# Sample attention with cached keys: from four 32-row strips and two sequences in flight to full-width matmuls and one

## The edit

The scores and the value product of a sequence no longer go to four 32-row strips. The block-diagonal query tile becomes 128 columns wide for each head pair (zeros outside that pair's 32), and four matmuls of 128 output rows accumulate into the whole bank. The value product takes all 128 probability columns against all 512 value columns: five accumulating matmuls of 128x512, of which the diagonal blocks are used. The scaled result is therefore 128x512 and takes four transposes, and eight copies of 64x16 bring it to qT, where two copies of 64x64 did. One sequence less is in flight: keys of q + 1 are transposed ahead of the transposes of q's probabilities, and scores of q + 1 follow q's value matmuls. The small transposed piece of the probabilities lies in bank 5 and no longer in bank 7.

```diff
--- before.py
+++ after.py
@@ -214,9 +214,9 @@
         PTs = at("PTs", [P, 5, P], A(138.5))
         sbias = at("sbias", [P, NK], A(126))
         Ss = at("Ss", [P, NK], X(0))
-        atts = at("atts", [P, P], X(3))
+        atts = at("atts", [P, DA], X(3))
         v16 = at("v16", [DEC, 2, DA], X(5))
-        qblk = at("qblk", [P, 2, HP, 2 * DEC], X(9))
+        qblk = at("qblk", [P, 2, 640], X(9))
 
         U = at("U", [P, HP, NP_TOK + 2], A(90))
         Us = at("Us", [P, HP, SEQS, DEC + 2], A(106.25))
@@ -406,7 +406,7 @@
                                  ).then_inc(s[f"v_in{q % 2}"], 16)
                     sp.dma_start(v16[:, q % 2, :], new_v_sample[0, q].rearrange("t h d -> t (h d)")
                                  ).then_inc(s[f"v_in{q % 2}"], 16)
-                sp.wait_ge(s["ks_at"], 2 * SEQS)
+                sp.wait_ge(s["ks_at"], H * SEQS)
 
             for u, halves in enumerate(ada_units):
                 wait(sp, s["unit_used"], u - 3)
@@ -631,7 +631,7 @@
                                           ).then_inc(s["qz_ok"], 1)
 
 
-            pool.wait_ge(s["ks_at"], 2 * SEQS)
+            pool.wait_ge(s["ks_at"], H * SEQS)
             pool.dma_start(st_in[:], state_conv[0].rearrange("s j c -> (s j) c")).then_inc(s["prev_in"], 16)
             pool.wait_ge(s["newc_sb"], 1)
             pool.dma_start(new_conv_sample[0].rearrange("s j c -> (s j) c"), newc[0:16, :]
@@ -838,25 +838,19 @@
                 nc.scalar.copy(kcT[:, 0:2, :], bank(0, 2).rearrange("p (m c) -> p m c", m=2)
                                ).then_inc(s["k_trc"], 1)
 
-            def old_exp(q):
+            old_keys_half(0)
+            for q in range(SEQS):
                 act.wait_ge(s["ks_sb"], q + 1)
                 wait(act, s["ks_pt"], q)
                 nc.scalar.activation(Ps[:], Ss[:], ACT.Exp, bias=negmax[:, 64 + q:65 + q],
                                      accum_out=rowsum[:, 64 + q:65 + q]).then_inc(s["ks_p"], 1)
-
-            old_keys_half(0)
-            old_keys_half(1)
-            old_exp(0)
-            for q in range(SEQS):
                 act.wait_ge(s["ks_pt"], q + 1)
                 wait(act, s["ks_pv"], q)
                 nc.scalar.copy(PTs[:, 0:4, :], ps[:, 6, :].rearrange("p (j c) -> p j c", c=P)
                                ).then_inc(s["ks_ptc"], 1)
-                nc.scalar.copy(PTs[0:DEC, 4, :], ps[0:DEC, 7, P:2 * P]).then_inc(s["ks_ptc"], 1)
+                nc.scalar.copy(PTs[0:DEC, 4, :], ps[0:DEC, 5, P:2 * P]).then_inc(s["ks_ptc"], 1)
                 if q + 1 < SEQS:
-                    old_exp(q + 1)
-                if q + 2 < SEQS:
-                    old_keys_half(q + 2)
+                    old_keys_half(q + 1)
 
 
             for m in range(HP):
@@ -1159,14 +1153,14 @@
             att_cols(NA // 2 - 1)
 
 
-            link(V.memset(qblk[:], 0.0))
+            link(V.memset(qblk[:, :, :], 0.0))
             dve.wait_ge(s["sb_in"], 16 * H)
 
             def queries(q):
                 wait(dve, s["ks_sc"], q - 1)
-                qv = qblk[:, q % 2]
-                V.tensor_copy(qv[0:HD, :, 0:DEC], qT[0:HD, :, NP_TOK + q * DEC:NP_TOK + (q + 1) * DEC]).then_inc(s["qb"], 1)
-                V.tensor_copy(qv[HD:P, :, DEC:2 * DEC], qT[HD:P, :, NP_TOK + q * DEC:NP_TOK + (q + 1) * DEC]
+                qv = qblk[:, q % 2, :].rearrange("p (a b) -> p a b", b=160)
+                V.tensor_copy(qv[0:HD, 0:HP, 0:DEC], qT[0:HD, :, NP_TOK + q * DEC:NP_TOK + (q + 1) * DEC]).then_inc(s["qb"], 1)
+                V.tensor_copy(qv[HD:P, 0:HP, DEC:2 * DEC], qT[HD:P, :, NP_TOK + q * DEC:NP_TOK + (q + 1) * DEC]
                               ).then_inc(s["qb"], 1)
 
             def old_keys_rest(q):
@@ -1177,12 +1171,17 @@
 
             def sample_cols(q):
                 dve.wait_ge(s["ks_att"], q + 1)
-                for h_ in range(2):
-                    rows = slice(HD * h_, HD * h_ + HD)
-                    got = ps[rows, 6, 0:P].rearrange("p (m h t) -> p m h t", m=HP, h=2)[:, :, h_, :]
-                    V.tensor_copy(qT[rows, :, NP_TOK + q * DEC:NP_TOK + (q + 1) * DEC], got).then_inc(s["ks_at"], 1)
-
-            def old_masked(q):
+                for h in range(H):
+                    m, rows = h // 2, slice(HD * (h % 2), HD * (h % 2) + HD)
+                    c = m * P + h * DEC
+                    V.tensor_copy(qT[rows, m, NP_TOK + q * DEC:NP_TOK + (q + 1) * DEC], ps[rows, 6, c:c + DEC]
+                                  ).then_inc(s["ks_at"], 1)
+
+            queries(0)
+            old_keys_rest(0)
+            for q in range(SEQS):
+                if q + 1 < SEQS:
+                    queries(q + 1)
                 dve.wait_ge(s["ks_sc"], q + 1)
                 wait(dve, s["ks_p"], q)
                 link(V.tensor_tensor_reduce(out=Ss[:], in0=bank(4, 2)[:, 0:NK], in1=sbias[:], scale=1.0,
@@ -1190,24 +1189,18 @@
                                             accum_out=rowmax[:, 64 + q:65 + q]))
                 V.tensor_scalar(negmax[:, 64 + q:65 + q], rowmax[:, 64 + q:65 + q], -1.0, None, ALU.mult
                                 ).then_inc(s["ks_sb"], 1)
-
-            for q in range(2):
-                queries(q)
-                old_keys_rest(q)
-                old_masked(q)
-            for q in range(SEQS):
-                if q + 2 < SEQS:
-                    queries(q + 2)
-                    old_keys_rest(q + 2)
+                if q >= 1:
+                    sample_cols(q - 1)
                 dve.wait_ge(s["ks_p"], q + 1)
-                link(V.reciprocal(rinv[:, 64 + q:65 + q], rowsum[:, 64 + q:65 + q]))
+                link.start(V.reciprocal(rinv[:, 64 + q:65 + q], rowsum[:, 64 + q:65 + q]))
+                if q + 1 < SEQS:
+                    old_keys_rest(q + 1)
                 dve.wait_ge(s["ks_pv"], q + 1)
                 wait(dve, s["ks_att"], q)
-                V.tensor_scalar(atts[:], ps[:, 7, 0:P], rinv[:, 64 + q:65 + q], None, ALU.mult
+                link.finish()
+                V.tensor_scalar(atts[:], bank(7), rinv[:, 64 + q:65 + q], None, ALU.mult
                                 ).then_inc(s["ks_ev"], 1)
-                sample_cols(q)
-                if q + 2 < SEQS:
-                    old_masked(q + 2)
+            sample_cols(SEQS - 1)
 
 
             g = 12 + 12 + 5 + NT
@@ -1719,9 +1712,6 @@
             pe.wait_ge(s["s_attc"], HP * NPT)
 
 
-            def strip(m):
-                return slice(2 * DEC * m, 2 * DEC * (m + 1))
-
             def old_keys_t(q):
                 r = q % 2
                 pe.wait_ge(s[f"k_in{r}"], 16 * (q // 2 + 1))
@@ -1735,42 +1725,40 @@
                 pe.wait_ge(s["k_trc"], 2 * q + 2)
                 pe.wait_ge(s["qb"], 2 * q + 2)
                 wait(pe, s["ks_sb"], q)
+                qb = qblk[:, q % 2, 0:512].rearrange("p (m c) -> p m c", m=HP)
                 for m in range(HP):
-                    mm(ps[strip(m), 4, :], qblk[:, q % 2, m, :], kcT[:, m, :], start=True, stop=True)
+                    mm(ps[:, 4, :], qb[:, m, :], kcT[:, m, :], start=(m == 0), stop=(m == HP - 1))
                 for m in range(HP):
-                    last = mm(ps[strip(m), 5, 0:DEC], qblk[:, q % 2, m, :], kTs[:, m, q * DEC:(q + 1) * DEC],
-                              start=True, stop=True)
+                    last = mm(ps[:, 5, 0:DEC], qb[:, m, :], kTs[:, m, q * DEC:(q + 1) * DEC],
+                              start=(m == 0), stop=(m == HP - 1))
                 last.then_inc(s["ks_sc"], 1)
 
-            for q in range(2):
-                old_keys_t(q)
-                sample_scores(q)
+            old_keys_t(0)
+            sample_scores(0)
             for q in range(SEQS):
                 r = q % 2
+                if q + 1 < SEQS:
+                    old_keys_t(q + 1)
                 pe.wait_ge(s["ks_p"], q + 1)
                 wait(pe, s["ks_ptc"], 2 * q)
-                wait(pe, s["ks_at"], 2 * q)
+                wait(pe, s["ks_at"], H * q)
                 for c in range(4):
                     tr(ps[:, 6, c * P:(c + 1) * P], Ps[:, c * P:(c + 1) * P], ident[:])
-                tr(ps[0:DEC, 7, P:2 * P], Ps[:, PAST:NK], ident[:]).then_inc(s["ks_pt"], 1)
-                if q + 2 < SEQS:
-                    old_keys_t(q + 2)
+                tr(ps[0:DEC, 5, P:2 * P], Ps[:, PAST:NK], ident[:]).then_inc(s["ks_pt"], 1)
                 pe.wait_ge(s["ks_ptc"], 2 * q + 2)
+                wait(pe, s["ks_ev"], q)
                 pe.wait_ge(s[f"v_in{r}"], 32 * (q // 2 + 1))
-                for c in range(5):
-                    for m in range(HP):
-                        cols = slice(m * P, (m + 1) * P)
-                        if c < 4:
-                            mm(ps[strip(m), 7, 0:P], PTs[:, c, strip(m)], vc[:, r, c, cols], start=(c == 0), stop=False)
-                        else:
-                            last = mm(ps[strip(m), 7, 0:P], PTs[0:DEC, 4, strip(m)], v16[:, r, cols],
-                                      start=False, stop=True)
```

(15 more changed lines are left out.)

## The program it belongs to

```python
def band_attention(q, k, v, q_pos, k_pos, k_valid, rel_bias):
    s = jnp.einsum('nqhd,nkhd->nhqk', q, k).astype(jnp.float32) * (HEAD_DIM ** -0.5)
    rel = jnp.clip(q_pos[:, None] - k_pos[None, :], -MAX_REL, MAX_REL) + MAX_REL
    s = s + rel_bias[:, rel].astype(jnp.float32)[None]
    s = jnp.where(k_valid[None, None, None, :], s, -1e30)
    p = jax.nn.softmax(s, axis=-1)
    return jnp.einsum('nhqk,nkhd->nqhd', p.astype(v.dtype), v)

def sample_attention(q, k_new, v_new, k_cache, v_cache, rel_bias):
    k = jnp.concatenate([k_cache.astype(k_new.dtype), k_new], axis=1)
    v = jnp.concatenate([v_cache.astype(v_new.dtype), v_new], axis=1)
    ...
    o = band_attention(q, k, v, q_pos, k_pos, k_pos >= 0, rel_bias)
```

## The kernel as it stood

| | |
|---|---|
| median of 3 runs (1782.38 to 1787.03) | 1783.86 us |
| the profiled execution: time / span | 1783.86 us / 1782.2 us |
| granted TensorE clock, mean | 0.962 |
| TensorE matmul busy, whole span | 1649.1 us (93%) |
| VectorE / ScalarE busy, whole span | 951.8 / 749.4 us (53% / 42%) |
| sample attention: first key transpose to the first matmul of the next stage | 428.55 to 486.57 us |
| granted clock 426.0-437.0, 437.0-455.3, 455.3-461.4, 461.4-467.5, 467.5-487.0 us | 1.00, 1.00, 0.74, 0.98, 0.88 |
| one sequence, start to start of the result's transpose (448.72, 454.83) | 6.11 us |
| scaled maximum on VectorE / Exp on ScalarE, mean of one | 708 / 732 ns |
| ScalarE's two copies of the transposed probabilities, mean of one | 585 and 250 ns |
| VectorE's copy of a result into qT, mean of one (two a sequence) | 222 ns |
| chain that ended last: TensorE share, all other engines and DMA together | 63%, 9% |

### Profiler output for the unedited kernel

The page is one execution under the profiler, slowest core; times in us unless marked ns, Lnnn a source line. Parts: engine busy times, 40 slices in busy tenths (PEclk is TensorE's granted clock), DMA queues, the critical chain, the costliest instruction groups (busy, mean ns, idle before and its releaser), DMA issues.

```text
span 1782.2 us, 22983 instructions
## 1 busy us (share of the span) xinstructions
PE 1649.1 (93%) x8755; PEld 1384.3 (78%) x8755; DVE 951.8 (53%) x1112; ACT 749.4 (42%) x869; POOL 171.2 (10%) x324
## 2 busy tenths in 40 slices
PE   6999999998899899999998994499999999999967
PEld 1249987887599899999997883378888888888843
DVE  0351102554402642222224656588989898989847
ACT  1222214664311121112112222177878787878743
POOL 2007201110000000000000000100000000000012
PEclk9999999999899999999998997699999999999988
DMA  9786312003721111122125334399999999999947
GB/s 341 282 255 239 104 57 77 1 1 112 242 68 37 36 40 49 54 65 73 54 61 198 125 112 165 133 359 418 415 412 410 416 415 415 411 418 408 410 169 277
DMA packets 136924, 371.39 MB, mean 208 GB/s; under 512 B 10211, under 2 KB 68619, under 8 KB 112146
## 3 DMA queue, kind: packets, MB, share of 16 engines
q1 hardware_dynamic: 113440, 289.92, 43.0%
q0 software_dynamic: 18496, 62.95, 9.9%
q10 hardware_dynamic: 4914, 17.49, 2.4%
HBM read 327.63 MB, written 47.91 MB: 211 GB/s over the span
## 4 chain that ended last, share of the span: by engine, by line
PE 63%; DVE 5%; DMA 2%; issue 1%; ACT 1%; SPq 0%; POOL 0%; DVEq 0%; ACTq 0%; PEldq 0%; POOLq 0%
PE ps L1570 20%; PE ps L1572 19%; PE ps L1571 19%; PE ps L1889 2%; PE ps L1839 1%; PE ps L1932 1%; DVE Y L1248 1%; PE ps L1858 1%; DVE yo L1534 1%; DMA ring_f<-in_w_o_dram 0%; DMA out_dram<-yo 0%; DVE ya L1523 0%; PE ps L1993 0%; DMA yb<-y_d,dest 0%; DVE mlo L1080 0%
## 5 line engine op out<-in xcount | busy, mean ns | idle before, releaser
L1080 DVE TENSOR_TENSOR mlo<-mraw,mhi 128x2048 fp32r<-128x2048 f32 x192 | 429.2, 2285 | 8.0 <-ACT mhi L915 7.1
L915 ACT CAST mhi<-mraw 128x2048 fp32r<-128x2048 f32 x192 | 357.3, 1914 | 23.5 <-DMA mraw<-in_w_e_down_dram 20.2
L1570 PE MATMUL ps<-hTh,ring_r 128*128 128x384 f32 x864 | 292.3, 338 | 9.0 <-DVE Y L1255 3.9
L1571 PE MATMUL ps<-hTl,ring_r 128*128 128x384 f32 x864 | 291.9, 338 | 0.0
L1572 PE MATMUL ps<-hTh,ring_r 128*128 128x384 f32 x864 | 291.8, 338 | 0.0
L1570 PE MATMUL ps<-mhi,xTh 128*128 128x512 f32 x512 | 204.4, 399 | 3.5 <-DVE xTl L1080 2.4
L1572 PE MATMUL ps<-mhi,xTl 128*128 128x512 f32 x512 | 201.0, 393 | 0.0
L1571 PE MATMUL ps<-mlo,xTh 128*128 128x512 f32 x512 | 200.7, 392 | 0.0
L1570 PEld LDWEIGHTS ps<-hTh,ring_r 128*128 128x128 f32 x864 | 164.7, 191 | 10.4 <-DVE Y L1255 4.6
L1572 PEld LDWEIGHTS ps<-hTh,ring_r 128*128 128x128 f32 x864 | 164.7, 191 | 0.0
L1571 PEld LDWEIGHTS ps<-hTl,ring_r 128*128 128x128 f32 x864 | 164.4, 190 | 0.0
(11 more groups left out here) (304 smaller groups left out, 2452.4 us busy)
## 6 DMA issues: line engine op xcount, KB each, us to landing
mraw<-in_w_e_gate_dram SPq DMA_DIRECT2D x64, 1024.0 KB
mraw<-in_w_e_up_dram SPq DMA_DIRECT2D x64, 1024.0 KB
mraw<-in_w_e_down_dram SPq DMA_DIRECT2D x64, 1024.0 KB, 7.0
aring<-in_w_ada_dram SPq DMA_DIRECT2D x24, 1024.0 KB
ring_f<-in_w_in_dram SPq DMA_DIRECT2D x80, 256.0 KB, 4.4
y_d<-yy ACTq DMA_DIRECT2D x32, 512.0 KB, 7.6
y_d<-zrow POOLq DMA_DIRECT2D x68, 128.0 KB, 2.0
kc<-in_cache_attn_k_dram SPq DMA_DIRECT2D x8, 1024.0 KB, 8.3
```

The source lines that it names most:

```text
L915: nc.scalar.copy(mhi[j][:], mraw[j][:]).then_inc(s["gu_hi" if j < 4 else "d_hi"], 1)
L1080: V.tensor_tensor(out, value, high.bitcast(F32), ALU.subtract).then_inc(sig, 1)
L1570: mm(out, xh, wh, start=start, stop=False)
L1571: mm(out, xh, wl, start=False, stop=False)
```

## Measured

The edit cost 2.9% of the run time.

The kernel takes 1836.86 us (median of 4, 1835.93 to 1838.71) against 1785.04 us before in the same comparison. The ratio is 1.0292, with a 95% interval of 1.0274 to 1.0310: slower by 52 us. The profiled execution of the changed kernel took 1841.71 us, 4.9 above that median, with a span of 1839.8 us; that of before took 1783.86.

What follows compares the result with a forecast made beforehand. TensorE's chain through the stage of the eight sample sequences was taken to set the end. 7 x 12.5 plus 7.5 entry and 10.5 exit made the stage 105.5 us for 58, with clock effects of 2 us either way: 1831 us, 1823 to 1840.

Steps and rivals of the forecast that it cites:

- A delay in this stage moves the end one to one: Stage of the eight sample sequences, 428.55 to 486.57 us: TensorE's chain runs on to the end, nothing absorbs a delay.
- Scores 4.3 us and values 4.3 us per sequence: Full-width products on TensorE: scores 8 x 0.43 + 8 x 0.11, values 10 x 0.43; together 6.2 us more per sequence.
- The price of a pass, 0.43 us: Cost of a full-width 512-column pass on TensorE, read from two passes between 416.78 and 417.64 us.
- ScalarE's two copies of the transposed probabilities are bare, 1.0 us: Before each sequence's values: with one sequence less in flight nothing covers these copies, about 1.0 us.
- Eight copies on VectorE are hidden or nearly: Copies of each sequence's result, eight in place of two: claimed to add no or nearly no bare time.
- A sequence takes 12.6 us: One sequence of the stage: 0.5 + 1.9 + 0.6 + 1.0 + 4.3 + 4.3 = 12.6 us against 6.1.
- Entry 7.5 us, exit 10.5 us: The two ends of the sample sequences' stage, added to 7 x 12.5 us for the sequences.
- Cache loads no longer hold TensorE back, and the next stage may start at a higher clock: Sample sequences' stage and the following one: could give back 2 us; a drop in clock could take as much.
- The stage was forecast at 105.5 us: Stage of the eight sample sequences: 7 x 12.5 plus 7.5 of entry and 10.5 of exit, 105.5 us for 58.
- The rival: Experiments' depth theory: strips with one in flight about 1835 us or above 1800; full width with two below 1800; no chance given.

## Review

### Why the prediction was right, and where its sum fell short

The main cause is that passes which had run at the same time, in four strips of the TensorE array, run one after another at full width. Scores and values of one sequence took 1.04 + 1.39 us before and 4.35 + 4.68 us after, 6.6 of the 7.2 us by which a sequence grew. With both products back in strips and everything else of the change's order kept, the kernel took 1778.8 us, against 1836.9 with the change and 1782.9 before the change in that comparison.

That passes overlap, not that short rows are cheap, was shown by exchanging two loops of the value product in the kernel before: the same matmuls, ten in a row to each strip, took 5.29 us a sequence instead of 1.39, and the kernel 1811.5 us. The trace before shows the overlap directly, in the score passes of one sequence (TensorE's timeline, the first two rows from narrow windows; start us, length us, instruction):

```profile
453.79 0.64 PE L1739 MATMUL ps<-kcT,qblk 128*32 128x512 f32 x4
454.24 0.61 PE L1739 MATMUL ps<-kcT,qblk 128*32 128x512 f32 x4
454.67 0.23 PE L1741 MATMUL ps<-kTs,qblk 128*32 128x16 f32 x8
```

Four score passes of 0.62 us each stand in 0.64 us, so they start within 0.02 us of one another. The other four start together 0.45 us later, and the next passes to these strips, the scores of the sequence's 16 own keys, 0.43 us after that: four strips side by side, one pass behind another in each. The four that start together are of four strips, since with the loops exchanged, where neighbours share a strip, even the two passes of one matmul started 0.13 us apart. The scores of the own keys go to another bank and are not added to the ones before them, and still follow at the distance of a whole pass. So it is not adding into the same outputs, which the exchanged loops also brought together, that keeps the passes of one strip apart.

The Trainium skill, page "TensorE: Matmul & The Clock Gate", section "Part 3: Packing small matmuls — row/col tiling", says that small matmuls addressed to separate tiles of the array run concurrently in it, and that the PSUM partition at which an output starts, a multiple of 32, picks its column tile. The trace agrees: 8 passes of 512 columns take 0.88 us in four strips and 3.54 us at full width, a factor of 4.0. The run with the loops exchanged adds that the order matters: ten passes in a row to one strip start one by one and take 1.32 us.

Point by point:

- *A delay in this stage moves the end one to one.* Right. The stage grew by 56.0 us, from 58.0 to 114.0, and the profiled execution by 57.9. The remaining 1.9 us lie outside the stage and stay unexplained.
- *Scores 4.3 us and values 4.3 us per sequence.* The scores were right (4.35). The values were 0.4 too small: 4.68 us. The price of a pass, 0.43 us, taken from prompt attention, was right; the four spacings of 0.51 to 0.54 us at the start of each group and behind its last pass were not in the sum, 0.39 us. What takes the 0.1 us there, no run shows.
- *ScalarE's two copies of the transposed probabilities are bare, 1.0 us.* Right: TensorE idles 0.82 us before the values, and the probabilities' block with the wait is 1.56 us, for which 1.6 had stood.
- *Eight copies on VectorE are hidden or nearly.* Short by 0.36 us. They take 1.59 us in all (64 of them averaging 171 ns, where two of 222 ns a sequence did before) and stand behind the scaled maximum, so the probabilities' transposes wait 0.36 us for the last of them in six sequences, and 2.11 in the last, where no next keys stand between.
- *A sequence takes 12.6 us.* It took 13.33, mostly from the two terms above: 0.38 + 0.36. The stage had been summed with 12.5 for each of seven, 87.5 us, where its own 12.6 gives 88.2; they took 93.1. These 5.6 us are the largest part of the miss.
- *Entry 7.5 us, exit 10.5 us.* Beside seven sequences these are the time up to the second sequence's keys and the time from the last sequence's probabilities on. The entry was right (7.6). The exit took 13.3 us, from 529.2 to 542.5: the eight copies of the result are bare twice (2.11 and 1.69 us idle), the scaling of a 128x512 result once (0.84), and the values' eight passes run 5.15 us, at a granted clock of 0.70, where they take 3.63 at the full one.
- *Cache loads no longer hold TensorE back, and the next stage may start at a higher clock.* Right in part. No wait for the cached keys is left, where four of them had held TensorE's weight loads for 2.8 us and its matmuls for 1.5. The next stage still has a stretch at the lower level at its start, over after 3.9 us where it had taken 5.7. The exit had one in both kernels. In the stage and the start of the next one together the lower level was granted for 6.8 us, where before it was for 13.4 (3.3 from 458.3 to 461.6 us, 10.1 from 482.2 to 492.3).

The stage was forecast at 105.5 us and took 114.0 in the profile, 8.5 more. The whole kernel missed by less, 1836.9 against 1831, and that is in part luck. Between the two profiled executions the kernel grew by 57.9 us, where the sum had 47.5; between the medians it grew by 51.8. The profiled execution was 4.9 us above its median, and where the other executions are shorter, no trace shows.

The rival, that it is the sequence less in flight that costs, fell. With full width and two in flight the kernel took 1848.0 us, and with strips and one in flight 1778.8. In this stage one in flight is the better order at full width (a sequence is 13.33 us against 13.66) and as good in strips (5.96 against 5.83 to 6.17), since it puts the next keys' transposes over the maximum, Exp and the result's copies, and pays only 0.82 us for ScalarE's copies.

### What to carry to other kernels

A block-diagonal product written as full-width matmuls computes zeros at full price: each 128x512 float32 pass cost 0.44 us here whether 32 or 128 of its output rows are wanted. Put small blocks at output partitions 0, 32, 64 and 96 and issue them in turn; the spacing of starts in the timeline, not the drawn length of a matmul (0.6 us in both kernels), tells whether they overlap. Before adding a second item in flight, list what TensorE waits for in each order: here the second one hid a wait of 0.82 us and opened one of 0.66, which grew to 1.78 when the result's copies became eight.

### What was not expected of the hardware

- The order of strips is worth nearly the whole factor: the same 40 passes took 1.39 us with the strips in turn and 5.29 us with ten passes per strip in a row. The two passes of a float32 matmul don't spoil it, as they don't stand side by side: in the scores four passes start together and the other four 0.45 us behind them, 0.88 us for all eight.
- The two value passes over 16 rows took 0.52 us each on average, more than the eight over 128 rows (0.45 us). Their rows are not the reason: inside the group of eight the passes start 0.43 us apart, and the first spacing of either group and the one behind its last pass are about 0.1 us longer. The group of two has these two spacings and no others.
- The kernel with strips and one sequence in flight was no slower than the kernel before and perhaps 0.15% faster: a ratio of 0.9985 (0.9974 to 0.9996). In its profile the stage took 53.4 us for 58.0, and 2.6 us of that stand in one sequence of before with a wait for cached keys and a stretch of lower clock. One execution of each was profiled, so whether that sequence is slow in every execution of before isn't shown.
